# Where the rotary queries of an attention layer are turned: VectorE out of PSUM in place of ScalarE and GpSimd

**Profile.** How to read it: one execution, slowest core, us unless ns; L and a number is a source line. 1 busy time by engine, 2 the same in 40 slices (tenths; PEclk the granted TensorE clock), 3 DMA queues, 4 the chain that set the end, 5 groups by cost and what they waited for, 6 DMA issues and landing times.

```text
span 2534.3 us, 37511 instructions; the slowest of 8 cores (2477.2 to 2534.3 us)
## 1 busy us (share of the span) xinstructions
PE 2430.7 (96%) x14326; PEld 1352.8 (53%) x14326; DVE 1182.2 (47%) x1545; ACT 543.1 (21%) x1053; POOL 238.0 (9%) x257
## 2 busy tenths in 40 slices
PE   6999999999999999999999999987888999999997
PEld 3555555555555555555555555444444566665443
DVE  4646766444544455443336333376666411124224
ACT  5872100000000000001001101455556200001013
POOL 1000000000000000000000000565556000000000
PEclk9999999999999999999999999999999999999999
DMA  8963444444444554440334445499996454448976
GB/s 169 247 155 84 139 137 138 144 148 155 140 146 143 157 157 141 128 116 25 117 117 133 133 115 119 73 131 128 131 134 136 154 154 144 143 144 251 318 247 208
DMA packets 127086, 373.76 MB, mean 147 GB/s; under 512 B 13616, under 2 KB 19376, under 8 KB 126640
## 3 DMA queue, kind: packets, MB, share of 16 engines
q1 hardware_dynamic: 106976, 311.81, 40.3%
q0 software_dynamic: 17616, 55.20, 15.7%
q10 hardware_dynamic: 2304, 4.20, 0.5%
HBM read 401.13 MB, written 58.79 MB: 181 GB/s over the span
## 4 chain that ended last, share of the span: by engine, by line
PE 88%; DMA 5%; DVE 2%; issue 2%; ACT 2%; POOL 1%; SPq 0%; ACTq 0%; POOLq 0%; DVEq 0%
PE ps L633 87%; DMA WQ_a<-w_uq_t 3%; PE ps L820 1%; POOL qt_a L1798 1%; DVE HB_a L1268 0%; DMA XG<-x_own 0%; ACT HB_a L1249 0%; DMA stg_a<-w_in_t 0%; ACT rl_a L1166 0%; DMA ust<-w_in_t 0%; DMA YB_a<-ysp 0%; SPq L1988 0%; ACTq L1251 0%; POOLq L2050 0%; POOL qt_a L1794 0%
## 5 line engine op out<-in xcount | busy, mean ns | idle before, releaser
L633 PE MATMUL ps<-XG,ws_a 128*128 128x360 bf16 (+2 forms) x7296 | 1272.7, 337 | 1.0 <-DVE ws_a L1268 1.0
L633 PEld LDWEIGHTS ps<-XG,ws_a 128*128 128x128 bf16 x7296 | 713.8, 98 | 554.8 <-issue 1.6
L1268 DVE TENSOR_TENSOR ws_a<-stg_a,g_in 128x1024 bf16<-128x1024 f32 x304 | 358.3, 1220 | 169.3 <-DMA stg_a<-w_in_t 169.3
L633 PE MATMUL ps<-XG,uw_a 128*128 128x360 bf16 (+1 forms) x1152 | 206.4, 342 | 24.9 <-DMA XG<-x_own 20.0
L633 PEld LDWEIGHTS ps<-XG,uw_a 128*128 128x128 bf16 x1152 | 113.3, 99 | 117.5 <-issue 33.1
L633 PE MATMUL ps<-YA_a,WO_a 128*128 128x360 bf16 x1024 | 159.4, 316 | 0.0
L633 PE MATMUL ps<-G_a,WO_a 128*128 128x360 bf16 x1024 | 158.8, 316 | 0.0
L633 PE MATMUL ps<-CQG_a,WQ_a 128*128 128x360 bf16 (+1 forms) x576 | 117.5, 360 | 31.1 <-DMA WQ_a<-w_uq_t 25.1
L1268 DVE TENSOR_TENSOR ACC_a<-ACC_a,PT_a 128x1024 f32<-128x1024 f32 (+7 forms) x128 | 133.5, 1043 | 22.9 <-ACT PT_a L1204 14.7
L1204 ACT ACTIVATE PT_a<-ps 128x1024 bf16<-128x1024 f32 (+7 forms) x152 | 106.6, 747 | 123.8 <-PE ps L820 63.4
L633 PEld LDWEIGHTS ps<-G_a,WO_a 128*128 128x128 bf16 x1024 | 100.2, 98 | 56.0
(11 more groups left out here) (152 smaller groups left out, 1799.6 us busy)
## 6 DMA issues: line engine op xcount, KB each, us to landing
stg_a<-w_in_t SPq DMA_DIRECT2D x304, 512.0 KB, 5.5
WO_a<-wbf SPq DMA_DIRECT2D x128, 512.0 KB, 4.3
wbf<-w_out_t POOLq DMA_DIRECT2D x64, 512.0 KB, 19.2
XA_a<-x_own SPq DMA_DIRECT2D x32, 360.0 KB, 4.2
outA<-HA_a SPq DMA_DIRECT2D x32, 360.0 KB, 13.4
ust<-w_in_t SPq DMA_DIRECT2D x21, 512.0 KB, 9.9
XG<-x_own POOLq DMA_DIRECT2D x15, 616.0 KB, 12.3
wst_a<-w_ckv SPq DMA_DIRECT2D x16, 576.0 KB, 5.4
```

Source lines behind the costliest of these rows:

```text
L633: return pe.e.matmul(o, l, r, start=start, stop=stop, skip_group_check=True)
L1268: return dve.e.tensor_tensor(out=o, in0=a, in1=b, op=op)
```

**Timings so far.**

| what | value |
|---|---|
| time, median of 3 runs | 2536.89 us (2536.74 to 2583.93) |
| the profiled execution: time | 2535.88 us |
| its span on the slowest core | 2534.3 us |
| spans of cores 0 to 3 (places a, b, c, d) | 2534.3, 2516.1, 2488.7, 2493.1 us |
| spans of cores 4 to 7 | 2534.3, 2523.1, 2483.8, 2477.2 us |
| busy of the slowest core: PE / DVE / ACT / POOL | 2430.7 / 1182.2 / 543.1 / 238.0 us |
| chain that ended last, by engine | PE 88%, DMA 5%, DVE 2%, issue 2%, ACT 2%, POOL 1% |
| of it: WQ_a<-w_uq_t, and POOL qt_a at L1798 | 3%, 1% |
| granted clock of cores 0 and 4 over the span | 0.989, 0.988 |

**Reference program.**

```python
q = einsum('bsr,re->bse', rmsnorm(c_q, q_norm_g), w_uq).reshape(b, s, 16, 192)
q_nope, q_pe = q[..., :128], q[..., 128:]
kv = einsum('bsr,re->bse', rmsnorm(c_kv, kv_norm_g), w_ukv).reshape(b, s, 16, 256)
q_pe = apply_rope(q_pe, cos, sin)          # [x1*c - x2*s, x2*c + x1*s], 64 wide
k_pe = apply_rope(k_rope, cos, sin)        # one for all heads
attn = chunk_causal_attention([q_nope, q_pe], [k_nope, k_pe], v)   # chunks of 64 tokens
y_attn = attn * silu(z_attn)
out = rmsnorm(x + einsum('bse,ed->bsd', [y_conv, y_attn], w_out)) * g_final
```

**Change tried.** For rotary queries, ScalarE no longer copies PSUM to the tile raw and GpSimd no longer forms the turned queries; VectorE does both products straight out of the PSUM bank and their sum. The bank is free for TensorE once the last of the products is done ("turn"). VectorE evicts the units of step x - 1 before it zeroes the masked corners of step x, and the division at the end of a block (finish) comes after that. ScalarE evicts all but the last two units of a step between that step's first and second exponential, in place of after both. Some tiles shrink from 512 columns to the widest block.

```diff
@@ place_tiles
+        self.VROT = self.place in VROT          # VROT = (0, 1, 2, 3)
-        self.raw = zsb(az, "raw", [512])
+        self.raw = [] if self.VROT else [zsb(az, "raw%d" % i, [max(self.blocks)]) for i in range(2)]
@@ pe_unit: what frees the bank
-    take(b_, (V if kind == "q" else A, u))
+    if kind == "r" and C.VROT:
+        take(b_, (V, ("turn", p, u[2])))
+    else:
+        take(b_, (V if kind == "q" else A, u))
@@ pe_scores
-    pe.wait_ge(*P.of("r", p, g))
+    pe.wait_ge(*(V if C.VROT else P).of("r", p, g))
@@ act_evict
-    if kind == "q":
+    if kind == "q" or (kind == "r" and C.VROT):
         return
@@ act_attention
+        made = C.units_at[x - 1] if x else []
+        soon = max(0, len(made) - 2)
         for i, (j, off, m1) in enumerate(ti):
...
                              scale=ATTN_SCALE).then_inc(*A(("exp", x, i)))
-        if x > 0:
-            for u in C.units_at[x - 1]:
-                act_evict(C, act, u)
+            if i == 0:
+                for u in made[:soon]:
+                    act_evict(C, act, u)
+        for u in made[soon:]:
+            act_evict(C, act, u)
@@ dve_evict
-    if u[0] == "s" and u[2]:
-        dve_finish(C, dve, u[1])
+    if u[0] == "r" and C.VROT:
+        _, p, g = u
+        a, b = C.GRP[g]
+        w = b - a
+        ps = C.cut(C.bank_of[u], g)
+        dve.wait_ge(*T.of(*u))
+        if C.r_before(p, g, 1) is not None:
+            dve.wait_ge(*V.of("r", *C.r_before(p, g, 1)))
+        dve_tt(dve, C.qt[:, 0, 0:w], ps, C.CSQ[:, 0, a:b], ALU.mult).then_inc(*V())
+        for r in range(0, 128, 32):
+            o = r + 32 if r % 64 == 0 else r - 32
+            dve_tt(dve, C.qt[o:o + 32, 1, 0:w], ps[r:r + 32], C.CSQ[r:r + 32, 1, a:b], ALU.mult).then_inc(*V(("turn", p, g)))
+        dve.wait_ge(*V.of("turn", p, g))
+        if p >= 2:
+            x = C.last_x(p - 2, g)
+            dve.wait_ge(*T.of("qk", x, len(C.step(x)[2]) - 1))
+        dve_tt(dve, C.QR[p % 2][:, a:b], C.qt[:, 0, 0:w], C.qt[:, 1, 0:w], ALU.add).then_inc(*V(u))
@@ dve_attention
+        made = C.units_at[x - 1] if x else []
+        for u in made:
+            dve_evict(C, dve, u)
         for i, off, m1 in C.masked(x):
...
-        if x > 0:
-            for u in C.units_at[x - 1]:
-                dve_evict(C, dve, u)
+        for u in made:
+            if u[0] == "s" and u[2]:
+                dve_finish(C, dve, u[1])
@@ pool_program, after(u)
-        if kind == "r":
+        if kind == "r" and not C.VROT:
```

More of the change, by code:

```diff
@@ L26 @@
 EARLY = 2
+VROT = (0, 1, 2, 3)
 NF = 6
@@ L300, in place_tiles @@
         self.KC = [zsb(az, "KC%d" % i, [2, 512], BF16) for i in range(self.NKC)]
-        self.ACC = zsb(az, "ACC", [2, 512])
-        self.ls = zsb(az, "ls", [2, 512], F32R)
-        self.rl = zsb(az, "rl", [2, 512])
+        self.ACC = zsb(az, "ACC", [2, max(self.blocks)])
+        self.ls = zsb(az, "ls", [2, max(self.blocks)], F32R)
+        self.rl = zsb(az, "rl", [2, max(self.blocks)])
         self.NOC = 2 if self.s0 == 0 else 1
-        self.OC = [zsb(az, "OC%d" % i, [2, 512]) for i in range(self.NOC)]
-        self.raw = zsb(az, "raw", [512])
-        self.qt = zsb(az, "qt", [2, 512])
+        self.OC = [zsb(az, "OC%d" % i, [2, max(self.blocks)]) for i in range(self.NOC)]
+        self.raw = [] if self.VROT else [zsb(az, "raw%d" % i, [max(self.blocks)]) for i in range(2)]
+        self.qt = zsb(az, "qt", [2, max(self.blocks)])
         self.QN = [zsb(az, "QN%d" % i, [2, n], BF16) for i in range(2)]
         self.QR = [zsb(az, "QR%d" % i, [n], BF16) for i in range(2)]
-        self.PT = [zsb(az, "PT%d" % i, [2, 512], BF16) for i in range(4)]
+        self.PT = [zsb(az, "PT%d" % i, [2, max(self.blocks)], BF16) for i in range(4)]
         self.onesr = zsb(az, "onesr", [128], F32R)
@@ L343, in place_tiles @@
         self.XR = []
-        while len(self.XR) < (6 if nA == 560 else 8) and max([b - a for a, b in xbz.left()] + [0]) >= 2048:
+        while len(self.XR) < (6 if nA < 640 and self.s0 and self.NG == 3 else 8) and max([b - a for a, b in xbz.left()] + [0]) >= 2048:
             self.XR.append(zsb(xbz, "XR%d" % len(self.XR), [512]))
@@ L554, in plan_attention, with r_nth, r_before @@
         self.WCE = max(1, int(NS * 0.85) // 64)
-    def r_before(self, p, g):
+    def r_nth(self, p, g):
+        return [u for u in self.first_units + self.unit_order if u[0] == "r"].index(("r", p, g))
+    def r_before(self, p, g, back):
         us = [u for u in self.first_units + self.unit_order if u[0] == "r"]
         i = us.index(("r", p, g))
-        return us[i - 1][1:] if i else None
+        return us[i - back][1:] if i >= back else None
     def last_of(self, kinds, p):
@@ L1171, in act_evict @@
         a, b = C.GRP[u[2]]
-        if C.r_before(p, u[2]) is not None:
-            act.wait_ge(*P.of("r", *C.r_before(p, u[2])))
-        act.e.activation(out=C.raw[:, 0:b - a], in_=C.cut(b_, u[2]), func=AF.Copy, scale=1.0).then_inc(*A(u))
+        if C.r_before(p, u[2], 2) is not None:
+            act.wait_ge(*P.of("r", *C.r_before(p, u[2], 2)))
+        act.e.activation(out=C.raw[C.r_nth(p, u[2]) % 2][:, 0:b - a], in_=C.cut(b_, u[2]), func=AF.Copy, scale=1.0).then_inc(*A(u))
     elif kind == "k":
@@ L1544, in dve_evict @@
 def dve_evict(C, dve, u):
-    if u[0] == "s" and u[2]:
-        dve_finish(C, dve, u[1])
+    T, V = C.T, C.V
+    if u[0] == "r" and C.VROT:
[15 more added lines that the diff above has]
+        dve_tt(dve, C.QR[p % 2][:, a:b], C.qt[:, 0, 0:w], C.qt[:, 1, 0:w], ALU.add).then_inc(*V(u))
     if u[0] != "q":
         return
-    T, V = C.T, C.V
     _, p, g, h = u
@@ L1617, in dve_attention @@
             dve.e.memset(C.PT[2 * (x % 2) + i][64:128, :, off:m1], 0.0).then_inc(*V(("ms", x, i)))
-        if x > 0:
-            for u in C.units_at[x - 1]:
-                dve_evict(C, dve, u)
+        for u in made:
+            if u[0] == "s" and u[2]:
+                dve_finish(C, dve, u[1])
     dve_sums(C, dve, C.NS - 1)
     for u in C.units_at[C.NS - 1]:
-        dve_evict(C, dve, u)
+        assert u[0] == "s"
+        if u[2]:
+            dve_finish(C, dve, u[1])
     dve_finish(C, dve, C.NGB - 1)
@@ L1789, in after @@
         kind, p = u[:2]
-        if kind == "r":
+        if kind == "r" and not C.VROT:
             a, b = C.GRP[u[2]]
             w = b - a
+            raw = C.raw[C.r_nth(p, u[2]) % 2]
             pool.wait_ge(*A.of(*u))
-            pool.e.tensor_tensor(out=C.qt[:, 0, 0:w], in0=C.raw[:, 0:w], in1=C.CSQ[:, 0, a:b], op=ALU.mult).then_inc(*C.P())
+            if C.r_before(p, u[2], 1) is not None:
+                pool.wait_ge(*C.P.of("r", *C.r_before(p, u[2], 1)))
+            pool.e.tensor_tensor(out=C.qt[:, 0, 0:w], in0=raw[:, 0:w], in1=C.CSQ[:, 0, a:b], op=ALU.mult).then_inc(*C.P())
             for r in range(0, 128, 32):
@@ L1797, in after @@
                 pool.wait_ge(*C.P.now())
-                pool.e.tensor_tensor(out=C.qt[o:o + 32, 1, 0:w], in0=C.raw[r:r + 32, 0:w], in1=C.CSQ[r:r + 32, 1, a:b], op=ALU.mult).then_inc(*C.P())
+                pool.e.tensor_tensor(out=C.qt[o:o + 32, 1, 0:w], in0=raw[r:r + 32, 0:w], in1=C.CSQ[r:r + 32, 1, a:b], op=ALU.mult).then_inc(*C.P())
             pool.wait_ge(*C.P.now())
```

**Outcome.** The edit hardly moved the run time (+0.49%).

The kernel takes 2550.82 us in the median of 8 runs, before it 2537.36 us measured beside it: ratio 1.0049, 95% interval 1.0039 to 1.0059, so half a per cent slower. The forecast was 2527 us. The profiled execution took 2552.09 us. In some executions the cores of one die show a lower granted clock and take some per cent longer; ratios and medians by core leave these out.

What follows compares the result with a forecast made beforehand. Cores 0 and 4 set the end at 2534.3 us; 13 us off core 0 gave about 2521 us. Core 5 would then bound the kernel, with 4 us of delay: 2527 us, range 2508 to 2553 us.

Steps and rivals of the forecast that it cites:

- The turn leaves the path: Core 0's attention: removing ScalarE's copy and GpSimd's products and sum, some 8 us a turn, takes the turn off the path.
- 13 us off core 0: Core 0: about 8 us from an earlier start of the casts, about 5 us in the last 80 us.
- only 4 us of delay for core 5: Core 5, bounding after core 0's gain: 4 us of delay assumed, giving 2527 us.
- The next weight load keeps its place behind the same casts on full DMA engines: Core 0's attention: query weights still wait behind GpSimd's queued output-weight casts, so only 13 us is gained.
- Up to 42 us more on VectorE of core 5, 4 us of delay: Core 5's attention: about four pairs of heads add up to 42 us to VectorE, delaying the core 4 us.
- the way that was named for a slower outcome: Core 5: VectorE keeps 49 us idle beside 42 us more; attention stretches 15%, to about 2600 us; over 2% slower: chance 0.04.

**Why the prediction was wrong.**

The main cause: VectorE's turn is a block of six operations, 4.25 us at 512 columns, in a queue that TensorE needs every few microseconds. While it runs TensorE waits: for the PSUM bank that the turn reads, and for zeroed corners and exponentials that stand behind it. With the four products over 32 partitions replaced by one over 128 and nothing else changed, the kernel took 2521.3 us in place of 2550.8. Place b (cores 1 and 5) sets the end after the change; there the waits also pull TensorE's clock down, and that costs more than the waits themselves.

- "The turn leaves the path." This is the step that failed, and two terms of the sum with it: 13 us off core 0, and only 4 us of delay for core 5. The forecast set the turn off the path because GpSimd's 8 us vanished. But in the kernel before, ScalarE's copy took 0.47 us at 360 columns, and TensorE never waited for the bank that it read; now the bank stays taken until the fifth product. On core 0 TensorE waited 39.1 us for that, more than the 25.1 us for the query weights that it had waited before. Core 0 went from 2534.3 to 2534.1 us, in the median of the executions from 2534.3 to 2538.9. On place b attention took 22.9 and 19.9 us more, where 4 were forecast, and that set the kernel's time. With the turn moved and both queues in their old order attention took 14.7 and 9.1 us more on cores 0 and 4 and 19.5 and 16.9 us more on cores 1 and 5.
- "The next weight load keeps its place behind the same casts on full DMA engines." Half right. The engines stayed full on place a (share 1.00 in 1640 to 1920), yet TensorE no longer waited for the weights: held by the turn, it came to them later. As the next bound it is real: with the shorter turn and GpSimd just as free, 23.5 us of that wait came back. With the turn back on GpSimd and both new orders kept it was 45.1 us, and the kernel took 2546.7 us although place b had become faster. The forecast priced this bound without the turn that stands ahead of it.
- "Up to 42 us more on VectorE of core 5, 4 us of delay." The load was put too high and the delay too low. VectorE's busy time there went from 231.35 to 225.35 us of 280, since its sums and casts became faster once GpSimd had stopped computing beside them. (The 42 us were reckoned at 360 columns; place b has blocks of 280, which take 0.446 us, so the same sum gives 38.) A share of busy time said nothing about the delay: what counts is how long one block on the queue keeps others waiting. For the same reason the way that was named for a slower outcome, a VectorE that is full, was the wrong mechanism; its 2600 us lay far above.
- The two new orders had no term in the sum. ScalarE's, evicting between the exponentials, took 11 us off attention on place b (560.4 to 549.7 us on core 1, in two kernels with the turn on VectorE that zero the corners first). VectorE's, evicting ahead of the zeroing, cost it 14 us (549.7 to 563.8), and next to nothing with GpSimd turning, where core 1 waited 2.7 us for corners. Behind a short eviction a late zeroing is free, behind a turn it is not.
- The clock had no term either. On core 1 the mean granted clock fell from 0.997 to 0.988 in the profiled executions, 23 us of the 34, and from 0.995 to 0.989 in the medians, 15 us of 23. In seven of the eight pairs of heads a gap of 2.4 us is followed by 3.4 us at 1.2 GHz, which loses 1.7 us, together 12; the first pair, with a wait of 3.1 us for the bank and one of 1.3 us right behind it, loses 5, and the 80 us from 2040 on (clock 0.96) lose another 3, in part behind a wait for a transfer.

Place d (cores 3 and 7) lost 28 and 31 us in the profiled executions. Of these 11 and 15 us lie in attention (768.2 to 779.3 us, and 764.2 to 779.5 us), and zeroing the corners ahead of the turn takes them back (767.6 and 765.7 us). The other 17 lie ahead of attention, where the diff changes nothing. They look like spread between executions, which no run settles: core 7's whole span goes from 2477.2 to 2507.6 us among executions of the kernel before, and on core 3 attention starts between 1335.1 and 1361.9 us in the six kernels profiled.

What stays open: why the wait for the query weights is 45.1 us with the turn on GpSimd and the new orders, where it was 25.1 us before; and which part of place b's gain of 14 to 18 us in that kernel belongs to its second tile for the raw copy.

**What to carry to other kernels.**

Before work moves to another engine, look not only at that engine's busy share but at what stands behind the new block in its queue, and how long a buffer or a PSUM bank stays taken: on place b 4.25 us in one piece cost TensorE 2.4 us at a time, although VectorE's total had not grown. Count an operation over 32 partitions at the full price of one over 128 (here 529 and 530 ns at 360 columns), and see whether the work can be cast into fewer, wider ones first. And where the reason for a move is a wait for another engine, ask what comes next: here the weight loads stood ready to take back up to 45 us.

**What the runs showed of the hardware.**

VectorE's sums, whose inputs both lie in SBUF, ran faster without GpSimd's arithmetic beside them; its evictions, which read PSUM, did not. Groups by form on core 1 in 1560:1985 (busy us, mean ns, idle before), before the change and after it:

```profile
L1268 DVE TENSOR_TENSOR ACC_b<-ACC_b,PT_b 128x1024 f32<-128x1024 f32 x84 | 115.5, 1375 | 6.6 <-ACT PT_b L1204 0.5
...
L1268 DVE TENSOR_TENSOR QN_b<-ps,RQB_b 128x280 bf16<-128x280 f32 x24 | 10.7, 446 | 9.1 <-PE ps L633 9.1
```

```profile
L1281 DVE TENSOR_TENSOR ACC_b<-ACC_b,PT_b 128x1024 f32<-128x1024 f32 x81 | 99.1, 1223 | 6.5 <-DVE ACC_b L1281 0.5
...
L1281 DVE TENSOR_TENSOR QN_b<-ps,RQB_b 128x280 bf16<-128x280 f32 x24 | 10.7, 448 | 15.3 <-PE ps L639 15.3
```

The sums fell from 1375 to 1223 ns, the evictions stayed at 446 and 448 ns. With the turn put back on GpSimd the sums took 1375 ns again. Not every form gained: the products of 128x1024 in the division took 1225 ns before and 1226 after. The Trainium skill, page "SBUF — State Buffer", section "SBUF: two separate sides", says that a VectorE operation with two SBUF inputs and a GpSimd operation that reads SBUF hold a shared port exclusively, one blocking the other; the trace agrees, by 152 ns in the mean of each sum here. This, and casts that fell in the same way (925 to 452 ns at 560 columns), is what paid for the turns on VectorE.

A gap of 2.43 us in TensorE's work was followed by 3.4 us at 1.2 GHz in seven of the eight pairs of heads, on core 1 and on core 5 alike. In the two kernels with the turn on VectorE that zero the corners first, the gap at the same place was 2.08 us in three pairs and 1.21 us in four: behind 2.08 us the clock fell in 6 of 12 cases, behind 1.21 us in none. So a gap of 2.4 us cost another 1.7 us behind it, and half of it cost nothing more.
